# Two layers of a hybrid decoder: prompt scores of two heads in row groups, the gate's input in the rotary tile, gate and sample norm begun sooner

**Trace summary.** One profiled execution on the slowest core, in us unless ns is written; L12 is line 12 of the kernel. 1 busy time (PEld: TensorE's weight loads), 2 busy tenths in 40 slices (PEclk: granted clock), 3 DMA queues, 4 the chain that ended last, 5 costly groups with the idle time before them and its releaser, 6 DMA issues.

```text
span 1248.6 us, 23962 instructions
## 1 busy us (share of the span) xinstructions
PE 1208.0 (97%) x9212; PEld 1088.3 (87%) x9212; DVE 799.0 (64%) x1347; ACT 511.9 (41%) x925; POOL 202.0 (16%) x342
## 2 busy tenths in 40 slices
PE   6999999989999899999999999999999999999998
PEld 6987877779997799999999877677899969999998
DVE  6577575675774776654556866756867567766442
ACT  5332432353352455643432324332544335665331
POOL 2252532410100000000012723225110000000000
PEclk9999999989999999999999999999999999999999
DMA  9625765753579555454575447557546793555452
GB/s 367 229 71 158 224 197 152 222 193 135 182 296 369 220 175 177 173 199 169 185 257 190 134 140 230 162 152 246 209 146 236 313 392 121 187 175 195 171 186 86
DMA packets 76912, 250.40 MB, mean 201 GB/s; under 512 B 11472, under 2 KB 46624, under 8 KB 56448
## 3 DMA queue, kind: packets, MB, share of 16 engines
q1 hardware_dynamic: 61408, 197.22, 44.8%
q0 software_dynamic: 13424, 45.47, 11.2%
q10 hardware_dynamic: 1968, 6.18, 1.3%
HBM read 241.60 MB, written 7.46 MB: 199 GB/s over the span
## 4 chain that ended last, share of the span: by engine, by line
PE 81%; DVE 7%; DMA 4%; ACT 3%; issue 3%; PEld 1%; POOLq 0%; POOL 0%; SPq 0%; DVEq 0%; ACTq 0%; PEldq 0%
PE ps L1493 51%; PE ps L1502 21%; DMA ring<-in_units 3%; PE ps L1773 2%; DVE ring_r L788 2%; PE ps L1936 1%; PEld ps L1493 1%; DVE ssn L1130 1%; PE ps L1733 1%; PE ps L1732 1%; DMA big<-in_pages 1%; ACT big_r L468 1%; ACT qkA L468 1%; DVE rB L811 1%; DVE xg_r L804 1%
## 5 line engine op out<-in xcount | busy, mean ns | idle before, releaser
L1493 PE MATMUL ps<-qkA_r,ring_r 128*128 128x264 f32 x880 | 253.3, 288 | 0.0
L1502 PE MATMUL ps<-wuq_b,latT 128*128 128x260 f32 x1024 | 251.0, 396 | 1.1 <-ACT sc L468 0.9
L1502 PEld LDWEIGHTS ps<-wuq_b,latT 128*128 128x128 f32 x1024 | 193.6, 195 | 47.1 <-issue 14.9
L389 POOL DMA_DIRECT2D big<-in_pages x256 | 138.6, 542 | 215.3 <-DVEq L752 185.0
L1493 PEld LDWEIGHTS ps<-qkA_r,ring_r 128*128 128x128 f32 x880 | 169.1, 192 | 0.0
L1493 PE MATMUL ps<-big_r,ring_r 128*128 128x264 f32 x512 | 145.5, 284 | 0.0
L788 DVE TENSOR_TENSOR ring_r<-ring,latT_r 128x2048 fp32r<-128x2048 f32 x41 | 94.0, 2292 | 55.2 <-ACT latT_r L468 54.3
L468 ACT ACTIVATE latT_r<-ring 128x2048 fp32r<-128x2048 f32 (+1 forms) x43 | 80.6, 1875 | 104.8 <-DMA ring<-in_units 104.8
L468 ACT ACTIVATE qkA<-ps 128x512 f32<-128x512 f32 x86 | 51.1, 594 | 150.5 <-PE ps L1502 145.2
L1493 PE MATMUL ps<-xg_r,latT_r 128*128 128x264 f32 (+1 forms) x384 | 110.2, 287 | 0.0
L1493 PE MATMUL ps<-qkA_r,latT_r 128*128 128x264 f32 x320 | 93.4, 292 | 9.3 <-DVE xg_r L804 9.0
(11 more groups left out here) (378 smaller groups left out, 2865.3 us busy)
## 6 DMA issues: line engine op xcount, KB each, us to landing
ring<-in_units SPq DMA_DIRECT2D x135, 1024.0 KB, 4.9
big<-in_pages POOLq DMA_DIRECT2D x256, 144.0 KB, 3.3
latT<-in_pages SPq DMA_DIRECT2D x256, 128.0 KB, 2.7
big<-in_units SPq DMA_DIRECT2D x12, 1024.0 KB, 9.8
mat<-in_mats POOLq DMA_DIRECT2D x2, 2048.0 KB, 12.1
mat<-in_units SPq DMA_DIRECT2D x4, 1024.0 KB, 8.8
xg<-in_memt SPq DMA_DIRECT2D x2, 1024.0 KB, 5.5
out_mk<-latT ACTq DMA_DIRECT2D x2, 1024.0 KB, 3.9
```

The lines of the kernel that those rows point to most:

```text
L389: pool.dma_start(lat[:, s, pg, :], pages[bass.ds(at_page[pg] * DEPTH + l, 1), :, 256:544] .rearrange("a p n -> p (a n)")).then_inc(lat_in[ ...
L1493: ins = mm(out, a(i, k), b(j, k), start=first and k + n == 0, stop=last and k == KD - 1 and n == 2)
L1502: ins = mm(out, a, b, start=i == 0, stop=i == len(pairs) - 1)
```

**Old kernel.**

| | before |
|---|---|
| median of 3 runs | 1247.49 us (1246.04 to 1249.57) |
| profiled execution, its own time | 1250.57 us |
| its span | 1248.6 us |
| TensorE matmul busy | 1208.0 us (97%) |
| VectorE busy | 799.0 us (64%) |
| ScalarE busy | 511.9 us (41%) |
| TensorE's share of the chain that ended last | 81% |
| mean granted TensorE clock | 0.985 |

**Task.**

```python
IN_SIZES = (Q_RANK, KV_RANK, QK_ROPE, GLA_HEADS * GLA_DK, GLA_HEADS * GLA_DK, GLA_HEADS * GLA_DV, GLA_GATE_RANK, GLA_OUT, POOL_WIDTH)
#           384     256      32       128                 128                 256                 16             256      256
h = _rmsnorm(x, norm_mix)
c_q, c_kv, k_rope, gq, gk, gv, g_low, g_r, u = _split_in(h @ w_in)
...
log_a = jax.nn.log_sigmoid((g_low @ w_gate_up + b_gate).astype(jnp.float32)) / GLA_TAU
...
s = jnp.einsum('bqhd,bkhd->bhqk', qb, k, preferred_element_type=jnp.float32) * scale   # 4 heads of 64 + 32
mask = k_pos[None, :] <= qpb[:, None]
```

**Patch.** The 16 rows of the gate's input move from a tile of their own into unused rows of the rotary key's tile, so the projection has 14 tiles in 7 units. The eighth unit is not loaded; the ring's counters are stepped over it. The gate's product is issued after the fifth unit instead of after the sixth, and VectorE and ScalarE begin the gate's work before the square sum's norm; the norm itself is done after tile 11 instead of tile 12. The swap of the samples' rotary halves and two transposes go between the two tiles of the last unit instead of behind the seventh of eight. The scores of the prompt are made two heads at a time: products of rows 0 to 63 and of rows 64 to 127 alternate, each into its own bank, and then those of 32 rows. The core of the diff:

```diff
-CQ, CKV, KR, GQ, GK, GV, GLOW, GR, UU, NZ = 0, 3, 5, 6, 7, 8, 10, 11, 13, 15
+CQ, CKV, KR, GQ, GK, GV, GLOW, GR, UU, NZ = 0, 3, 5, 6, 7, 8, 5, 10, 12, 14
+IN_TILES = NZ // 2
...
+    def skip(self):
+
+        self.n += 1
+        self.start -= 1
...
-          23: (4, 0), 24: (4, 2), 25: (4, 3), 27: (4, 6), 28: (4, 7), 29: (5, 0), 30: (5, 1), 31: (5, 2), 34: (5, 6),
+          23: (4, 0), 24: (4, 2), 25: (4, 3), 27: (4, 6), 29: (5, 0), 31: (5, 2), 34: (5, 6),
...
-        hi_in2 = [within(big_r, 4608, UNIT), within(sq_rf, 0, UNIT), hi_a, hi_b]
+        hi_in2 = [within(big_r, 4608, UNIT), within(big_r, 4608 + UNIT, UNIT), hi_a, hi_b]
...
-                    load_units(U_IN - 1, 1, 1)
+                    load_units(IN_TILES - 1, 1, 1)
                 else:
-                    load_units(U_IN, 0)
+                    load_units(IN_TILES, 0)
+
+                sp.wait_ge(sems["unit_used"], at["unit_used"].free())
+                sp.sem_inc(unit_in[IN_TILES % SLOTS], 16)
...
                 d_power(of_sample, P, 2 * B)
-                split_units(1, hi_in2)
+                at["unit_used"].next()
                 act.wait_ge(sems["s_raw"], l + 1)
                 f(s_sq, s_raw, ACT.Square).then_inc(sems["s_sq"], 1)
-                d_power(of_sample, QK, 2 * H * B)
 
                 act.wait_ge(sems["gate_in"], l + 1)
                 soft = gates[:, L_SOFT, :]
                 step(f(soft, gates[:, L_A, :], ACT.Abs))
                 step(f(soft, soft, ACT.Exp, scale=-1.0))
                 f(soft, soft, ACT.Ln, bias=1.0).then_inc(sems["gate_soft"], 1)
+                d_power(of_sample, QK, 2 * H * B)
...
                         tell("s_raw")
+                        freed(v.tensor_scalar(gates[:, L_A, :], tile()[:, 0:T], gain[:, B_GATE:B_GATE + 1], None, ALU.add))
+                        tell("gate_in")
+                    elif i == 10:
+                        wait("gate_soft")
+                        step(v.scalar_tensor_tensor(gates[:, L_A, :], gates[:, L_A, :], 0.0, gates[:, L_SOFT, :], ALU.min, ALU.subtract))
+                        for c in range(4):
+                            step(v.tensor_tensor_scan(gates[:, L_BC, 64 * c:64 * c + 64], ones[:, 0:64], gates[:, L_A, 64 * c:64 * c + 64],
+                                                      0.0, ALU.mult, ALU.add))
+                        step(v.tensor_scalar(bl[:, :], gates[:, L_BC, 63:256:64], 1 / 16, None, ALU.mult))
+                        tell("gate_la")
                     elif i == 11:
                         freed(v.tensor_scalar(of_sample[1][0:QK, :], tile()[0:QK, 0:64], 1 / QK, EPS, ALU.mult, ALU.add))
                         tell("d_moment")
-                        freed(v.tensor_scalar(gates[:, L_A, :], tile()[:, 0:T], gain[:, B_GATE:B_GATE + 1], None, ALU.add))
-                        tell("gate_in")
-                    elif i == 12:
                         d_newton(of_sample, QK, 64)
...
                         step(v.tensor_scalar(q_sin, s_norm[:, 0, :], sin_s, None, ALU.mult))
-                        wait("gate_soft")
-                        step(v.scalar_tensor_tensor(gates[:, L_A, :], gates[:, L_A, :], 0.0, gates[:, L_SOFT, :], ALU.min, ALU.subtract))
-                        for c in range(4):
-                            step(v.tensor_tensor_scan(gates[:, L_BC, 64 * c:64 * c + 64], ones[:, 0:64], gates[:, L_A, 64 * c:64 * c + 64],
-                                                      0.0, ALU.mult, ALU.add))
-                        step(v.tensor_scalar(bl[:, :], gates[:, L_BC, 63:256:64], 1 / 16, None, ALU.mult))
-                        tell("gate_la")
-                    elif i == 13:
+                    elif i == 12:
                         t = tile()[0:QK, 0:64]
...
+                at["unit_hi"].skip()
...
-                    elif part in (27, 28, 29, 30):
-                        freed(v.tensor_tensor(sS[:, part - 27, :], tile()[:, 0:384], con[:, C_MASK:C_MASK + 384], ALU.add))
+                    elif part in (27, 29):
+                        for h in (part - 27, part - 26):
+                            freed(v.tensor_tensor(sS[:, h, :], tile()[:, 0:384], con[:, C_MASK:C_MASK + 384], ALU.add))
...
+                        if before_last and (i, a) == (n_units - 1, 1):
+                            before_last()
...
+                        pe.wait_ge(sems["z_ready"], NZ * l + 6)
+                        ready(product(bank()[:, 0:T], [(mat[0:16, M_GATE:M_GATE + P], z[0:16, GLOW, :])]))
                     elif i == 5:
                         wait("s_sq")
                         ready(mm(bank()[0:QK, 0:64], ones[0:QK, 0:QK], s_sq, start=True, stop=True))
-                        pe.wait_ge(sems["z_ready"], 15 * l + 11)
-                        ready(product(bank()[:, 0:T], [(mat[0:16, M_GATE:M_GATE + P], z[0:16, GLOW, :])]))
-                    elif i == 6:
-                        wait("s_norm")
-                        ready(mm(bank()[0:QK, 0:64], swap[0:QK, 0:QK], s_norm, start=True, stop=True))
-                        t = bank()
-                        pe.sem_inc(passed["pe"], 1)
-                        for k in range(2):
-                            ins = nc.tensor.transpose(t[0:B, k * P:k * P + P], z[:, GV + k, TP:T], ident)
-                        ready(ins)
-
-                normed_projection(U_IN, hi_in, 1, hi_in2, sample, l == 0)
+
+                def turn_samples():
+
+                    wait("s_norm")
+                    ready(mm(bank()[0:QK, 0:64], swap[0:QK, 0:QK], s_norm, start=True, stop=True))
+                    t = bank()
+                    pe.sem_inc(passed["pe"], 1)
+                    for k in range(2):
+                        ins = nc.tensor.transpose(t[0:B, k * P:k * P + P], z[:, GV + k, TP:T], ident)
+                    ready(ins)
+
+                normed_projection(IN_TILES, hi_in, 2, hi_in2, sample, l == 0, turn_samples)
+
+                owed.append((at["tile_ready"].next(0), "unit_used"))
+                at["unit_used"].next()
...
-                    elif part in (27, 28, 29, 30):
-                        h = part - 27
-                        if h == 0:
+                    elif part in (27, 29):
+                        if part == 27:
                             wait("qk_ready")
-                        t = bank()
-                        i, n_rows, r_rows = h // 2, slice(64 * (h % 2), 64 * (h % 2) + 64), slice(32 * h, 32 * h + 32)
+                        i = part // 2 - 13
+                        two = [bank(), bank()]
+
                         for c0, q0, keys_to in ((0, 0, P), (P, P, TP)):
-                            mm(t[:, c0:c0 + keys_to], normed[n_rows, i, q0:q0 + P], normed[n_rows, 4 + i, 0:keys_to], start=True, stop=False)
-                            ins = mm(t[:, c0:c0 + keys_to], normed[r_rows, 2, q0:q0 + P], normed[r_rows, 3, 0:keys_to], start=False, stop=True)
-                        ready(ins)
+                            for j in range(2):
+                                rows = slice(64 * j, 64 * j + 64)
+                                mm(two[j][:, c0:c0 + keys_to], normed[rows, i, q0:q0 + P], normed[rows, 4 + i, 0:keys_to],
+                                   start=c0 == 0, stop=False, skip_group_check=True)
+                        for c0, q0, keys_to in ((0, 0, P), (P, P, TP)):
+                            for j in range(2):
+                                rows = slice(64 * i + 32 * j, 64 * i + 32 * j + 32)
+                                ins = mm(two[j][:, c0:c0 + keys_to], normed[rows, 2, q0:q0 + P], normed[rows, 3, 0:keys_to],
+                                         start=False, stop=True, skip_group_check=True)
+                                if c0:
+                                    ready(ins)
```

More of the change, by code:

```diff
@@ L403, in _ @@
                 wait_ge(sems["lat_used"], at["lat_used"].free())
-                wait_ge(sems["z_ready"], 15 * l + 8)
+                wait_ge(sems["z_ready"], NZ * l + 8)
                 load(at_page, 0, range(PAGES))
@@ L407, in _ @@
                 pool.dma_start(gvs, gvs_n).then_inc(gvs_out, 16)
-                wait_ge(sems["z_ready"], 15 * l + 15)
+                wait_ge(sems["z_ready"], NZ * l + NZ)
                 wait_ge(gvs_out, 16 * (l + 1))
@@ L537, in _ @@
                 split_units(2, hi_in2)
-                act.wait_ge(sems["z_ready"], 15 * l + 5)
+                act.wait_ge(sems["z_ready"], NZ * l + 5)
                 f(s_sq5, z[:, 0:5, TP:T], ACT.Square).then_inc(sems["s_lat_sq"], 1)
@@ L558, in _ @@
                 f(ea[:, :], gates[:, L_A, TP:T], ACT.Exp, scale=1 / 16).then_inc(sems["gate_exp"], 1)
-                act.wait_ge(sems["z_ready"], 15 * l + 15)
+                act.wait_ge(sems["z_ready"], NZ * l + NZ)
                 f(squares[:, 0:5, :], z[:, 0:5, 0:TP], ACT.Square).then_inc(sems["lat_sq"], 1)
@@ L893, in _ @@
                 for i in range(NZ):
-                    if i % 2 == 0 and i // 2 < U_IN - 2 and (l or i):
```

(3 more changed lines are left out.)

**Effect.** The kernel now needs 0.82% less time.

| | before | after |
|---|---|---|
| median, runs of the same chip | 1246.76 us (1244.76 to 1249.57, 4 runs) | 1236.97 us (1235.82 to 1238.10, 4 runs) |
| ratio to before | | 0.9918, 95% interval 0.9898 to 0.9939 |
| profiled execution, its span | 1250.57 us, 1248.6 us | 1237.98 us, 1235.8 us |
| mean granted TensorE clock of that execution | 0.985 | 0.984 |

The kernel became 9.8 us faster. The two traces differ by 12.8 us, since the traced execution of before was one of its slower ones.

What follows compares the result with a forecast made beforehand. The prediction took TensorE to bound the kernel: 1247.5 us less 5.9 for the dropped tile and 6 for the scores gives 1235.6, and about 1 us of new small waits makes 1236.5 us, range 1230.5 to 1242.

Steps and rivals of the forecast that it cites:

- The bound: Input projection and prompt scores: TensorE bounds both, the chain of waits runs along its matmuls; other engines matter only if TensorE must wait.
- The scores, forecast at 6 us: Prompt scores: neighbouring products in different rows and banks can overlap, leaving 9 to 12 us of 16.6, a gain of 6 us.
- its upper bound: Prompt scores: the gain was put between 2 us (weight loads hidden only) and 8.3 us (time halved).
- each instruction's weight load: Prompt scores: rows need not overlap as well as column groups, since each instruction still loads its own 128-column weights.
- The dropped tile, forecast at 5.9 us: Input projection: the fifteenth tile, 24 matmuls in 2.94 us on the chain, goes in each of two layers, saving 5.9 us.
- What it no longer has to issue comes off the time almost whole: Both changed places: matmuls TensorE is spared shorten the kernel by nearly their full time.
- one slow stretch that it expected to remain: Input projection, after the samples' small matmuls: a unit takes 7.56 us, about 1.6 us over twice one tile.
- The swap within the last unit: Last projection unit: the swap between its tiles needs the samples' norm; one tile of matmuls, 2.94 us, should just cover it.
- 1 us set aside for waits: Whole kernel: about 1 us of the gain is given back in new small waits.

**Why the prediction was right in the sum and wrong in its parts.**

The main cause of the measured 9.8 us is the overlap of the score products on TensorE. With the scores changed alone the kernel took 1237.65 us where the kernel before took 1247.32, and with the changed kernel's score products put one head after the other, everything else kept, it took 1246.92 us: no gain was left that can be measured.

**The bound.** The forecast took TensorE to bound both places. For the scores this held: in the traces the changed kernel was 3.0 us ahead at the first score product and 7.35 us ahead at the first softmax exponential of the first layer (217.69 us before, 210.34 after), and in the second layer its lead grew from 13.7 to 18.1 us over the same stretch. That is 4.4 us in each layer, 8.8 us in all, close to the 9.7 us that the scores brought alone. For the end of the projection it did not hold: there VectorE's work now ends the first layer's stage, though TensorE waits only 0.6 us for it.

**The scores, forecast at 6 us.** The mechanism was right, the size too small: eight heads went from 16.6 us to 6.8 us on the chain, not to 9 to 12, so the gain went past the 8.3 us that the forecast took for its upper bound. The failing step was the thought that each instruction's weight load would keep the overlap from being full. With one head after the other a pair took 3.40 us, with products of different rows and banks side by side 1.71 us: a factor of two, weight loads included. The other part, from 4.14 to 3.40 us, came with the order within a head: both products of 64 rows first and then both of 32 rows, where before the two sizes took turns. What in that order saves the time was not isolated.

**The dropped tile, forecast at 5.9 us.** This is the step that was wrong: "What it no longer has to issue comes off the time almost whole." With the projection's 14 tiles and the moved sample work alone (the projection-only kernel), the kernel took 1247.34 us, the time of before (interval of the ratio 0.9969 to 1.0023). The work did become shorter: span times mean granted clock, averaged over 10 executions and 27 of before, fell by 5.3 us. But by the same estimate the clock took 4.5 us of it back, because more time was spent at the lower level, 1.2 GHz (mean granted clock 0.983 against 0.987), and the forecast had no term for that beyond one slow stretch that it expected to remain. The changed kernel shows the same beside the kernel with the scores alone: 3.8 us less work, 3.2 us more lost to the clock (4 and 6 executions). The traces show two new waits, each with a slow stretch behind it in some of the kernels, and slow stretches that have no such cause in sight.

First, VectorE's work behind the last tile, from the samples' queries to the decayed gates, takes 8.7 us in the new order and TensorE comes to its end first: it waited 2.3 us in the projection-only kernel and 0.6 us in the changed one, where the kernel before had no wait: there TensorE came to the gates 0.6 us after VectorE was done, behind a slow stretch of its own (granted clock 0.81 from 70 to 79 us). The gates' inputs were ready sooner, but this stretch hangs on the last tile, and nothing in the change shortens it. It became longer: GpSimd's pool sums (of the projection's last two tiles), which wait for the earlier samples' values and the last tile, now begin 2.4 us after the queries' copy and not 3.8 us, so two of VectorE's operations are held by them and not one, at 1.2 us each. With the pool sums held back until the gates were done, the stretch took 6.3 us, TensorE's wait was gone, the projection-only kernel took 1245.07 us and the changed kernel 1232.54 us. The wait in itself is small, 2.5 us over both layers in the projection-only kernel and 0.8 us in the changed one. Behind the 2.3 us wait the granted clock was at the lower level, and the next eight instructions took 2.90 us instead of 1.75. That the hold's gain came through the clock fits these estimates but is not shown apart.

The Trainium skill, on the page SBUF — State Buffer, section "SBUF: two separate sides", says that VectorE and GpSimd share a pair of ports, which is an exclusive lock for a VectorE operation in a 2-port mode or with two inputs in SBUF: whichever operation starts first has the pair for the whole instruction. The trace agrees: the held 8 by 8 operation began 0.09 us after GpSimd's and ended at 73.25 us, 0.03 us after it.

Second, in the second layer a unit of weights took 7.3 us to land and not 5.9 to 6.1, and TensorE waited 0.9 us for what is made from it; so it was in all five traced kernels with 14 tiles and in none of the three others. In the projection-only kernel this took the 1.3 us by which it was ahead of the kernel before. In four of the five a slow stretch stands right behind it. Why the transfer is longer stays open.

Other changes of the clock even out or stay open. In the first layer the gate's product now stands right behind the samples' forty small matmuls, and from 45 to 60 us the granted clock was 0.77 in the changed kernel and 0.89 before; but the first unit of that layer ran at full clock where it did not before (6.07 us, 7.61 before), so this part comes out even. Which of the other slow stretches belong to the change stays open: their places differ from one traced execution to the next. The longest, in the projection-only kernel behind the first layer's scores, at a granted clock of 0.50 from 205 to 215 us, has no match of that length in the other traces.

**The swap within the last unit.** The forecast feared that the swap, now between the two tiles of the last unit, would wait for the samples' norm. It did not: the swap followed the first tile without a wait, 0.14 us, then 0.22 us for the transposes.

So the total, 1236.5 us forecast and 1236.97 measured, was met by luck: one term was too small by about 3.7 us and another too large by 5.9, with 1 us set aside for waits.

**What to carry to other kernels.**

Small products that stand next to each other can overlap when they read different rows of the array and write different banks; issue them in turn, not head by head. When work is taken from the engine that bounds a stage, ask which other engine's work hangs on the same last tile and how long it is: here 8.7 us of VectorE work was hidden only as long as TensorE was busy or slow. Split a measured time into work and time lost to the lower clock before you say that a saving is gone: here 5.3 us of work had come off and 4.5 us of clock hid it. And look at what GpSimd does in those microseconds, since an operation that is moved forward there can hold VectorE's.

**What the runs showed of the hardware that was not expected.**

- Products overlapped only where rows and banks both differed. Before, the second head's products alternated between rows 64 to 127 and rows 32 to 63, but into one bank, and took as long as the first head, whose products share rows 0 to 31 (0.41, 0.41, 0.63 and 0.62 us). The second head on the chain of the kernel before:

```profile
196.95 0.42 PE ps L1732 x2
197.37 0.41 PE ps L1733 x2
197.78 0.63 PE ps L1732 x2
198.41 0.62 PE ps L1733 x2
```

  In the new order, alternating rows and banks, a pair of heads takes half of what it takes one head after the other (1.71 and 3.40 us). The Trainium skill, page TensorEngine Tiling (Array Packing), section "Gotcha 1: PSUM Pressure", says that different row tiles write to different banks and cannot use one bank at once; these rows agree, but they do not single out the bank: before, products of 64 and of 32 rows also took turns, and each second one added to the columns of the one ahead of it.
- A VectorE operation that is held by GpSimd shows as a long operation and not as idle time: 1.45 us on 8 by 8 numbers that take 0.16 us when GpSimd is quiet.
- A wait can come with a loss of its own. TensorE waited 4.0 us for VectorE, until 81.4 us, in the kernel with the last tile twice; the granted clock was 0.50, the lower level, from 80 to 85 us, and the four operations behind the wait took 1.03 us. They took 1.03 us too behind the 2.3 us waits of the projection-only kernel and of the one with the score products one head after the other, and 0.60 us, at full clock, behind the 0.6 us wait of the changed kernel.
